# Gate projection in pieces between the recurrence's steps, PSUM and buffers laid out anew, 512 columns a matmul in the second half

## The chip, the cores and the metric

One of the eight cores of a Trainium2 chip runs the program. The metric is the device time of one execution in microseconds (us), the median of several runs.

## The reference, cut to what matters

One layer of a hybrid decoder: 1024 new tokens of width 1024 with zero initial state, and 8 samples of 8 tokens each that go on from stored states. `p = h @ w_in` is split into the queries, keys, values and output gates of eight heads, and o of each head is gated before the output projection:

```python
qa, ka, va, ga, lra, qb, fb, ib, gb = jnp.split(p, idx, axis=-1)
# per chunk of 32 tokens, bi = cumsum(log_a):
q_in, k_in = qi * exp(bi), ki * exp(-bi)
att = where(mask, q_in @ k_in.T, 0)
o = q_in @ S + att @ vi
S = exp(b_last) * S + (ki * exp(b_last - bi)).T @ vi
# after the recurrence:
oa = head_rmsnorm(oa, onorm_a) * silu(ga)        # group B: gb
x = x + concat(oa, ob) @ w_o
x = x + (silu(h2 @ w1) * (h2 @ w3)) @ w2         # h2 = RMSNorm(x)
```

Outputs are the normed tokens and the new states. `ga` and `gb`, 1024 columns together, are the output gates' projection; nothing needs it before `o` is gated.

## The kernel before

All products run as three matmuls of split float32 (`three`, L1530 to L1534: high by high, low by high, high by low), into the one PSUM tensor `ps` of 8 banks of 512 columns. The 1024 tokens are done in two halves of 512 (`h` = 0, 1); the first half has the 64 sample tokens with it.

Within a half the order on the tensor engine (PE) is fixed by hand:

1. Ten units of 256 projected columns, channels on the partitions (`A_UNITS`): queries, keys, forget gates, and, as the last four, the output gates. A unit is 2 channel tiles x 2 token chunks (256 columns, the second 320 with the samples) x 8 x `three`. ScalarE (ACT) and VectorE (DVE) empty the banks (`evacuate`).
2. A narrow unit for the low-rank gate, then four units of values (`token_major`, and L1707 to L1711 for the last one). ACT applies sigmoid and silu here, silu to all output gates too (L853), and GpSimd (POOL) scales these (L471).
3. The recurrence: four steps `c` of 128 tokens (four chunks of 32 each). PE: transposes of the decayed keys (L1733), scores of eight heads (L1748 to L1753), key-value products (L1763), sums of squares of the step before (`sums`, L1720), and o (L1789, L1791). Around it ACT takes exponentials (`exps`, `exp_d`), copies the transposed keys (L889) and o (`copy_o`) and takes the inverse roots (`rstd`, L751, L753); DVE makes the decayed queries and keys (`prep`, L1135 to L1147), masks the scores, adds to the state (`update_state`, L1179) and norms o; POOL makes decay factors, `k_st` and `q_st` (L512, L519) and multiplies o by its gates (`gate`, L483). The buffers `q_in`, `k_in`, `k_out`, `q_st`, `q_64`, `k_64` are double; transposed keys, key-value products, sums, scores and o lie in different banks (`kT_bank`, 4 and 5, 2 and 3, 0 and 1, 6 and 7).
4. In the first half the samples' scores, transposes and o (L1774 to L1822), which is full of matmuls of 8 columns.
5. Four units of the output projection (`O_UNITS`), tile by tile, in the first half with the samples' state products (`sample_piece`, L1849) between the tiles, then the next stage's transposes.

Each weight unit is loaded by the SP queue into one buffer `raw0`, rounded by ACT (`split_hi`, L634) and the rest taken by DVE (`split_lo`, L1033), in that order on those queues; two slots of `whi` and `wlo` hold two units. After both halves comes the feed-forward part (11 groups), which the change leaves as it is. Every engine works through its instructions in the order written; semaphores are the only links.

Of the kernel before, what the change touches and what calls it, by code (L numbers as in the profile page):

```python
# [11 lines left out]
P = 128  # L27
# [16 lines left out]
CH = 32  # L44
# [8 lines left out]
A_UNITS, V_UNITS, O_UNITS = 10, 4, 4  # L53
# [13 lines left out]
C_M8 = C_M32 + SLOTS * SC  # L67
C_SMASK = C_M8 + SLOTS * NS
C_BMASK = C_SMASK + NS
C_ALL = C_BMASK + SB  # L70

# [31 lines left out]
S_PLACES = [[0, 2, 1, 3], [4, 5, 6, 7]]  # L103

# [11 lines left out]
def build(nc, x_prompt, x_sample, state_gla, state_hgrn, wstream_a, wstream_l, wstream_b, wstream_f,  # L116
          consts, pvec, w_a2, norm_final,
          y_prompt, y_sample, new_gla_p, new_hgrn_p, new_gla_s, new_hgrn_s):
    with ExitStack() as ctx:
# [39 lines left out]
        fac = tensor(mix, "fac", [P, 2, SLOTS, 4 + 4 + 2 + 2 + 1 + 4])  # L159
        hscope = ExitStack()  # L160
# [6 lines left out]
        tscope = ExitStack()  # L167
        q_in, k_in, k_out, q_st, q_64, k_64 = [], [], [], [], [], []

        for j in (1, 0):  # L170
            for name, bufs, width in (("q_in", q_in, SC), ("k_in", k_in, SC), ("k_out", k_out, SC),
                                      ("q_st", q_st, SC), ("q_64", q_64, SC // 2), ("k_64", k_64, SC // 2)):
                bufs.insert(0, tensor(tscope, f"{name}{j}", [P, SLOTS, width]))
            if j == 1:
                kT_st = tensor(tscope, "kT_st", [P, SLOTS, SC])
            else:
                k_st = tensor(tscope, "k_st", [P, SLOTS, SC])
        tscope.close()
# [20 lines left out]
        tensor(ffn, "f_gap", [P, 1616])  # L199
# [9 lines left out]
        s_state = x_res[:, 0:SLOTS, :].rearrange("p s (b v) -> p s b v", b=SB)  # L209

# [20 lines left out]
        m8 = con[:, C_M8:C_M8 + SLOTS * NS]  # L231
# [15 lines left out]
        h_lo_used = sem("h_lo_used")  # L247
# [16 lines left out]
        silu_done, sig_done, f_done, lnf_done, k_done = (  # L264
            sem("silu_done"), sem("sigmoid_done"), sem("forget_done"), sem("log_forget_done"), sem("k_done"))
        az_done, aze_done, azl_done, zm_done, la_done = (
            sem("abs_z_done"), sem("exp_abs_z"), sem("ln1p_done"), sem("min_z_done"), sem("log_alpha_done"))
        la2_done, b_done, g_done, qs_done = sem("log_decay_done"), sem("cumsum_done"), sem("gate_scaled"), sem("q_scaled")
# [9 lines left out]
        on_dve, og_pool, og_dve = sem("o_normed"), sem("o_gated"), sem("last_o_gated")  # L278
# [26 lines left out]
        def _(sp):  # L305
# [44 lines left out]

            def load_o(u0, r):
                load_unit(u0 + O0_UNIT + r, wstream_b[V_UNITS + r])

            for h in range(2):
                u0 = h * HALF_UNITS
                for r in range(O0_UNIT):
# [9 lines left out]
                    elif r == L_UNIT:  # L366
                        load_unit(u, wstream_l, L_SIZE)
                    else:
                        load_unit(u, wstream_b[r - V0_UNIT])
# [1686 lines left out]
```

## Time and profile before

| | us |
|---|---|
| median of 3 runs | 1487.27 |
| lowest, highest | 1478.19, 1488.52 |
| the profiled execution, its span | 1480.2 |
| PE busy in it | 1458.5 |
| DVE, ACT, POOL busy | 629.2, 361.6, 104.6 |

The page gives no other time of the profiled execution than its span, from the first to the last instruction. An engine's busy time is the time in which at least one of its instructions runs; matmuls overlap, so that a busy PE says nothing of how densely it is filled.

### The profile page before, as it was taken

Reading aid. Unit: us, or ns where it says so; the run is one execution under the profiler, and the core shown is the slowest. Engines: PE = TensorE matmul, PEld = TensorE weight load, DVE = VectorE, ACT = ScalarE, POOL = GpSimd, SP = SyncE. Lnnn points to the kernel's source line nnn. Section 1 sums busy time; section 2 is a strip of 40 time slices with the busy share of each in tenths; the row PEclk is TensorE's granted clock in tenths of the full one; section 3 lists DMA queues with packets and bytes.
Section 4 is the critical chain, followed back from the end, with each engine's and each line's share of the span. In section 5 each row is a group of like instructions: output and inputs, shape, how many; then the busy total and the mean of one; then the engine's idle time right before and its main releaser. Section 6 shows DMA issues by size and latency. Waiting matters only on the chain.

```text
span 1480.2 us, 21856 instructions
## 1 busy us (share of the span) xinstructions
PE 1458.5 (99%) x9390; PEld 1361.1 (92%) x9390; DVE 629.2 (43%) x963; ACT 361.6 (24%) x520; POOL 104.6 (7%) x123
## 2 busy tenths in 40 slices
PE   7999999999999999999999999999999999999997
PEld 7999987899999997799999999999999898989896
DVE  5322357546322356565343433334342525252526
ACT  5222534431221443455101010101010111111114
POOL 0000433200000063200000000000000000000000
PEclk9999988879999996899999999999999999999999
DMA  4621201225222210022101111110101010101003
GB/s 173 171 85 60 86 29 58 70 69 177 86 85 89 85 58 29 1 97 72 58 29 57 32 54 56 51 61 29 57 28 57 28 57 28 57 28 57 28 1 121
DMA packets 28114, 94.54 MB, mean 64 GB/s; under 512 B 2176, under 2 KB 15648, under 8 KB 19232
## 3 DMA queue, kind: packets, MB, share of 16 engines
q1 hardware_dynamic: 28064, 93.81, 18.0%
q8 instruction: 39, 0.64, 0.2%
q14 instruction: 11, 0.09, 0.0%
HBM read 85.81 MB, written 8.00 MB: 63 GB/s over the span
## 4 chain that ended last, share of the span: by engine, by line
PE 96%; DVE 2%; ACT 1%; issue 1%; POOL 0%; DMA 0%; DVEq 0%; SPq 0%; ACTq 0%; POOLq 0%
PE ps L1532 26%; PE ps L1533 26%; PE ps L1534 26%; PE ps L1748 2%; PE ps L1763 2%; PE ps L1791 1%; PE ps L1789 1%; PE ps L1753 1%; PE ps L1720 1%; PE ps L1751 1%; PE ps L1849 1%; PE ps L1822 1%; PE ps L1539 1%; PE ps L1540 1%; PE ps L1570 1%
## 5 line engine op out<-in xcount | busy, mean ns | idle before, releaser
L1532 PE MATMUL ps<-f_hi,whi 128*128 128x384 f32 (+1 forms) x1056 | 347.9, 329 | 0.6 <-DVE f_lo L1067 0.6
L1533 PE MATMUL ps<-f_lo,whi 128*128 128x384 f32 (+1 forms) x1056 | 347.7, 329 | 0.0
L1534 PE MATMUL ps<-f_hi,wlo 128*128 128x384 f32 (+1 forms) x1056 | 347.6, 329 | 0.0
L1457 DVE TENSOR_TENSOR gated<-gated,ps 128x384 f32<-128x384 f32 (+1 forms) x66 | 35.1, 532 | 402.7 <-ACT gated L953 402.7
L1532 PEld LDWEIGHTS ps<-f_hi,whi 128*128 128x128 f32 x1056 | 198.4, 188 | 1.1 <-issue 0.8
L1533 PEld LDWEIGHTS ps<-f_lo,whi 128*128 128x128 f32 x1056 | 198.4, 188 | 0.5
L1534 PEld LDWEIGHTS ps<-f_hi,wlo 128*128 128x128 f32 x1056 | 198.4, 188 | 0.0
L953 ACT ACTIVATE gated<-ps 128x384 f32<-128x384 f32 (+1 forms) x66 | 31.3, 474 | 667.9 <-PE ps L1534 667.9
L1532 PE MATMUL ps<-h_hi,whi 128*128 128x256 f32 (+1 forms) x624 | 180.2, 289 | 0.5 <-DVE h_lo L1067 0.4
L1534 PE MATMUL ps<-h_hi,wlo 128*128 128x256 f32 (+1 forms) x624 | 179.8, 288 | 0.0
L1533 PE MATMUL ps<-h_lo,whi 128*128 128x256 f32 (+1 forms) x624 | 179.7, 288 | 0.0
L1488 DVE TENSOR_TENSOR x_res<-ps,x_res 128x512 f32<-128x512 f32 x198 | 132.6, 688 | 63.8 <-PE ps L1534 63.8
L1533 PE MATMUL ps<-wlo,g_hi 128*128 128x512 f32 x352 | 137.2, 390 | 0.0
L1532 PE MATMUL ps<-whi,g_hi 128*128 128x512 f32 x352 | 137.1, 390 | 0.0
L1534 PE MATMUL ps<-whi,g_lo 128*128 128x512 f32 x352 | 137.0, 389 | 0.0
L1532 PEld LDWEIGHTS ps<-h_hi,whi 128*128 128x128 f32 x624 | 117.6, 188 | 1.1 <-DVE h_lo L1067 0.7
L1533 PEld LDWEIGHTS ps<-h_lo,whi 128*128 128x128 f32 x624 | 117.6, 189 | 0.0
L1534 PEld LDWEIGHTS ps<-h_hi,wlo 128*128 128x128 f32 x624 | 117.6, 188 | 0.0
L1534 PEld LDWEIGHTS ps<-whi,g_lo 128*128 128x128 f32 x352 | 66.1, 188 | 13.9
L1532 PEld LDWEIGHTS ps<-whi,g_hi 128*128 128x128 f32 x352 | 66.1, 188 | 13.5
L1533 PEld LDWEIGHTS ps<-wlo,g_hi 128*128 128x128 f32 x352 | 66.1, 188 | 13.3
L1532 PE MATMUL ps<-whi,pr_main 128*128 128x256 f32 x256 | 75.3, 294 | 0.7 <-DVE pr_main L1091 0.7
(270 smaller groups left out, 2164.4 us busy)
## 6 DMA issues: line engine op xcount, KB each, us to landing
raw<-in_wstream_f SPq DMA_DIRECT2D x33, 1024.0 KB, 4.8
raw<-in_wstream_a SPq DMA_DIRECT2D x19, 1024.0 KB, 4.8
raw<-in_wstream_b SPq DMA_DIRECT2D x16, 1024.0 KB, 4.7
x_res<-in_x_prompt SPq DMA_DIRECT2D x12, 512.0 KB, 5.7
out_y_prompt<-x_res SPq DMA_DIRECT2D x7, 512.0 KB, 2.6
x_res<-in_state_hgrn SPq DMA_DIRECT2D x4, 512.0 KB, 8.7
val<-in_x_prompt SPq DMA_DIRECT2D x4, 512.0 KB, 5.4
out_new_hgrn_s<-x_res SPq DMA_DIRECT2D x4, 512.0 KB, 4.7
```

Source lines behind the costliest of these rows:

```text
L953: nc.scalar.activation(gated[:, st % 2, 0:w], ps[:, 2 * (st % 2), 0:w], ACT.Silu).then_inc(silu_f, 1)
L1457: nc.vector.tensor_tensor(gated[:, s, 0:w], gated[:, s, 0:w], ps[:, 2 * s + 1, 0:w], ALU.mult).then_inc(gm_done, 1)
L1488: nc.vector.tensor_tensor(x, ps[:, 4 + m % 4, :], x, ALU.add).then_inc(y_dve, 1)
L1532: nc.tensor.matmul(out, a_hi, b_hi, start=first, stop=False)
L1533: nc.tensor.matmul(out, a_hi, b_lo, start=False, stop=False)
L1534: return nc.tensor.matmul(out, a_lo, b_hi, start=False, stop=last)
L1539: nc.tensor.matmul(out, a, b_hi, start=first, stop=False)
L1540: return nc.tensor.matmul(out, a, b_lo, start=False, stop=last)
L1570: last = nc.tensor.transpose(ps[:, bank, j * P:(j + 1) * P], scratch[:, k // 4, (k % 4) * P:(k % 4 + 1) * P], ident)
L1720: nc.tensor.matmul(ps[:, 2 + g, :].rearrange("p (n t) -> p n t", n=4), ones, sum_place(C, g), start=True, stop=True).then_inc(ss_pe, 1)
L1748: nc.tensor.matmul(ps[:, g, o:o + SC], k_in[j][r, slot, :], q_in[j][r, slot, :], start=True, stop=True)
L1763: last = nc.tensor.matmul(ps[lo:lo + kw, bank, at * V:(at + 1) * V], kT_st[:, slot, lo:lo + kw], val[:, c, n * V:(n + 1) * V], start=True, ...
```

## The change: what it does

The output gates' four units leave the first part and become units of their own (`G_UNITS`) after the values; the output projection's follow them. They are cut into pieces of one channel tile and one chunk (24 matmuls), and `G_PIECES[h][c]` says how many pieces stand at the four places of step `c`: before the transposes (0), before the scores (1), before o (2), after o (3). A finished tile is read from PSUM by ACT in three passes (exp, ln, exp: a sigmoid) and by DVE in one (projection x gain x sigmoid); after a unit's second tile both split the weights of the unit after the next. DVE, no longer POOL, multiplies o by the gates. Transposed keys, key-value products and sums now share banks 2 and 3, scores and o banks 0 and 1; banks 4 to 7 are the gates'. `e_pos`, `e_neg`, `k_out`, `q_64`, `k_64` are single, in rows of `x_res`, and queries and keys are decayed in place. Tiles of the output projection (`o_tile`) fill the last step. In the second half the first part and the gates have matmuls of 512 columns. On SP the reloads of `x` move behind the last scores.

```diff
-A_UNITS, V_UNITS, O_UNITS = 10, 4, 4
+A_UNITS, V_UNITS, G_UNITS, O_UNITS = 6, 4, 4, 4
 L_UNIT = A_UNITS
 L_SIZE = KT_D * RANK2
 V0_UNIT = L_UNIT + 1
-O0_UNIT = V0_UNIT + V_UNITS
+G0_UNIT = V0_UNIT + V_UNITS
+O0_UNIT = G0_UNIT + G_UNITS
 HALF_UNITS = O0_UNIT + O_UNITS
 F0_UNIT = 2 * HALF_UNITS
-A_TILES = 2 * A_UNITS
+A_TILES = 2 * (A_UNITS + G_UNITS)
...
+G_COLS = [[(0, 256), (256, 256 + NS)], [(0, HALF)]]
+G_PIECES = [[(2, 2, 2, 1), (1, 2, 2, 1), (1, 1, 1, 0), (0, 0, 0, 0)],
+            [(1, 1, 1, 0), (1, 1, 1, 0), (1, 0, 1, 0), (0, 0, 0, 0)]]
+def g_pieces(h, c, at):
+    done = sum(sum(G_PIECES[h][m]) for m in range(c)) + sum(G_PIECES[h][c][:at])
+    return range(done, done + G_PIECES[h][c][at])
+def g_piece(h, n):
+    q = n % len(G_COLS[h])
+    g, ft = divmod(n // len(G_COLS[h]), 2)
+    return g, ft, q
+def g_bank(h, g, ft, q):
+    return 4 + 2 * ft + q if h == 0 else (6, 4)[g % 2] + ft
+def o_bank(h, r):
+    return (4, 0)[r % 2] if h == 0 else (4, 6)[r % 2]
...
+        work = [x_res[:, first:first + 3, :].rearrange("p a d -> p (a d)") for first in (6, 0)]
+        def work_part(first, width):
+            return [w[:, first:first + SLOTS * width].rearrange("p (s t) -> p s t", s=SLOTS) for w in work]
+        e_pos, e_neg, k_out = work_part(0, SC), work_part(SLOTS * SC, SC), work_part(2 * SLOTS * SC, SC)
+        q_64, k_64 = work_part(3 * SLOTS * SC, SC // 2), work_part(3 * SLOTS * SC + SLOTS * SC // 2, SC // 2)
...
+                sp.wait_ge(att_pe, 2 * (u_chunks(h)))
+                sp.wait_ge(pool_k, u_chunks(h))
                 if h == 0:
-                    sp.wait_ge(la_done, 1)
                     reload_x([2, 3])
+                    sp.dma_start(x_res[0:NS, 8, :], x_sample).then_inc(xr_ld, 16)
...
+                factors(C0)
+                decay_k(C0)
+                for c in range(NSC):
+                    if c + 1 < NSC:
+                        factors(C0 + c + 1)
+                    decay_q(C0 + c)
+                    if h == 0 and c == NSC - 1:
+                        pool.wait_ge(on_dve, 4)
+                        nc.gpsimd.memset(s_att, 0.0)
+                        nc.gpsimd.memset(sq_pair, 0.0).then_inc(s_zero, 1)
+                    if c + 1 < NSC:
+                        decay_k(C0 + c + 1)
...
+            def gate_tiles(h, c, at):
+                last_q = len(G_COLS[h]) - 1
+                for n in g_pieces(h, c, at):
+                    g, ft, q = g_piece(h, n)
+                    if q < last_q:
+                        continue
+                    m = 2 * G_UNITS * h + 2 * g + ft + 1
+                    u = HALF_UNITS * h + G0_UNIT + g
+                    if ft == 0:
+                        act.wait_ge(gp_pe, G_UNITS * h + g + 1)
+                    else:
+                        act.wait_ge(used, u + 1)
+                    bank = g_bank(h, g, ft, 0)
+                    src = (ps[:, bank:bank + 2, 0:256].rearrange("p q (c t) -> p q c t", c=2) if h == 0
+                           else ps[:, bank, :].rearrange("p (q c t) -> p q c t", q=2, c=2))
+                    tile = p_main[:, :, GT + 2 * g + ft, :].rearrange("p (q c) t -> p q c t", q=2)
+                    nc.scalar.activation(tile, src, ACT.Exp, scale=-1.0).then_inc(ge_act, 1)
+                    act.wait_ge(ge_act, m)
+                    nc.scalar.activation(tile, tile, ACT.Ln, bias=ones[:, 0:1]).then_inc(gn_act, 1)
+                    act.wait_ge(gn_act, m)
+                    nc.scalar.activation(tile, tile, ACT.Exp, scale=-1.0).then_inc(gs_act, 1)
+                    if ft == 1:
+                        split_hi(u + 2)
...
                 for c in range(NSC):
                     C = C0 + c
-                    if c + 1 < NSC:
-                        exps(C + 1)
+                    if c >= 1:
+                        rstd_main(C - 1)
+                    gate_tiles(h, c, 0)
                     act.wait_ge(kt_pe, C + 1)
                     if C >= 1:
                         act.wait_ge(kv_pe, C)
-                    if c == 0:
-                        act.wait_ge(used, u0 + O0_UNIT)
-                    nc.scalar.activation(kT_st[:, 0:4, :], ps[:, kT_bank(c), :].rearrange("p (s t) -> p s t", s=4), ACT.Copy)
-                    nc.scalar.activation(kT_st[:, 4:6, :], ps[:, kT_bank(c) + 1, 0:256].rearrange("p (s t) -> p s t", s=2),
+                    nc.scalar.activation(kT_st[:, 0:4, :], ps[:, 2, :].rearrange("p (s t) -> p s t", s=4), ACT.Copy)
+                    nc.scalar.activation(kT_st[:, 4:6, :], ps[:, 3, 0:256].rearrange("p (s t) -> p s t", s=2),
                                          ACT.Copy).then_inc(kt_act, 1)
                     if c + 1 < NSC:
+                        exps(C + 1)
+                    gate_tiles(h, c, 1)
+                    if c + 1 < NSC:
                         exp_d(C + 1)
+                    else:
+                        out_hi(C0)
+                        out_hi(C0 + 1)
...
+                    dve.wait_ge(gs_act, m)
+                    if h == 0:
+                        nc.vector.tensor_copy(p_samp[:, GT + 2 * g + ft, :], ps[:, bank + 1, 256:256 + NS])
+                    last = nc.vector.scalar_tensor_tensor(out=tile, in0=src, scalar=gain, in1=tile,
+                                                          op0=ALU.mult, op1=ALU.mult)
+                    last.then_inc(gt_dve, 1)
+                    if ft == 1:
+                        dve.sem_inc(ev_v, 1)
+                        split_lo(u + 2)
...
                 for c in range(NSC):
                     C = C0 + c
                     sample = (h == 0 and c == NSC - 1)
+                    gate_tiles(h, c, 0)
+                    if c >= 1:
+                        norm_o(C - 1)
+                    gate_tiles(h, c, 1)
+                    if c == NSC - 1:
+                        gate_o(C0)
+                        gate_o(C0 + 1)
...
+                    gate_tiles(h, c, 2)
                     if c + 1 < NSC:
                         prep(C + 1)
+                    else:
+                        out_lo(C0)
+                        out_lo(C0 + 1)
...
                     update_state(C)
-                    if c == 0:
-                        cumsum(2)
-                        split_lo(u0 + O0_UNIT)
-                    if c == 1:
-                        cumsum(3)
-                        if bc:
-                            cumsum(NSC)
-                    if c >= 2:
-                        out_lo(C - 2)
-                dve.wait_ge(o_act, 2 * (C0 + NSC))
-                dve.wait_ge(g_done, h + 1)
-                o = p_main[:, NSC - 1, 0:NH, :]
-                nc.vector.tensor_tensor(o, o, p_main[:, NSC - 1, GT:GT + NH, :], ALU.mult).then_inc(og_dve, 1)
+                    if c + 2 < NSC:
+                        cumsum(c + 2)
+                    gate_tiles(h, c, 3)
...
+                def gates(c, at):
+                    for n in g_pieces(h, c, at):
+                        g, ft, q = g_piece(h, n)
+                        u = u0 + G0_UNIT + g
+                        s = slot_of(u)
+                        if ft == 0 and q == 0:
+                            pe.wait_ge(lo_done, u + 1)
+                        if h == 0 and g == 0:
+                            pe.wait_ge(ev_a, 2 + act_copies_before(u - 1))
+                            pe.wait_ge(ev_v, u + 1)
+                        elif h == 0:
+                            pe.wait_ge(gt_dve, 2 * (g - 1) + ft + 1)
+                        elif g < 2:
+                            pe.wait_ge(ev_a, 2 + act_copies_before(u0 + G0_UNIT))
+                            pe.wait_ge(ev_v, u0 + G0_UNIT + 2)
+                        else:
+                            pe.wait_ge(gt_dve, 2 * G_UNITS + 2 * (g - 2) + ft + 1)
+                        w_hi = whi[s][:].rearrange("p (k n) -> p k n", k=KT_D)
+                        w_lo = wlo[s][:].rearrange("p (k n) -> p k n", k=KT_D)
+                        a = slice(ft * P, (ft + 1) * P)
+                        col, w = G_COLS[h][q]
                         for k in range(KT_D):
-                            if low:
-                                last = nc.tensor.matmul(o, h_lo[:, k, a], w_hi[:, k],
-                                                        start=(k == 0 and t % 2 == 0), stop=False)
-                            else:
-                                nc.tensor.matmul(o, h_hi[:, k, a], w_hi[:, k], start=False, stop=False)
-                                last = nc.tensor.matmul(o, h_hi[:, k, a], w_lo[:, k], start=False,
-                                                        stop=(k == KT_D - 1 and (t % 2 == 1 or t == 4)))
-                    last.then_inc(h_lo_used if low else used, 1)
+                            last = three(ps[:, g_bank(h, g, ft, q), 0:w], w_hi[:, k, a], w_lo[:, k, a],
+                                         h_hi[:, k, col:col + w], h_lo[:, k, col:col + w], k == 0, k == KT_D - 1)
+                        if q == len(G_COLS[h]) - 1:
+                            last.then_inc(used if ft else gp_pe, 1)
...
                 def sums(C):
+                    pe.wait_ge(st_done, C + 1)
...
+                    gates(c, 0)
                     pe.wait_ge(pool_k, C + 1)
-                    if c >= 2:
-                        pe.wait_ge(ln_act, 2 * (C - 1))
+                    if c == 0:
+                        pe.wait_ge(ev_a, 2 + act_copies_before(u0 + G0_UNIT))
+                        pe.wait_ge(ev_v, u0 + G0_UNIT + 2)
+                    else:
+                        pe.wait_ge(ln_act, 2 * C)
...
+                    gates(c, 1)
                     pe.wait_ge(prep_done, C + 1)
...
+                    gates(c, 2)
+                    if c == NSC - 1:
+                        o_tile(0, 0)
                     pe.wait_ge(pool_q, C + 1)
                     if C == 0:
                         pe.wait_ge(zero_state, 1)
+                    else:
+                        pe.wait_ge(st_done, C)
...
+                    gates(c, 3)
+                    if c == NSC - 1:
+                        o_tile(0, 1)
+                    sums(C)
...
+                if h == 0:
+                    sample_piece(0)
+                    sample_piece(1)
+                    pe.wait_ge(s_osq, 2)
+                    for g in range(2):
+                        last = nc.tensor.matmul(
+                            ps[:, g, 4 * NS:8 * NS].rearrange("p (n t) -> p n t", n=4),
+                            ones, sum_place(0, g, True), start=True, stop=True)
+                    last.then_inc(s_ss, 1)
+                    o_tile(0, 3)
+                    for m in range(2, 4):
+                        sample_piece(m)
+                    o_tile(0, 4)
+                    for m in range(4, 6):
+                        sample_piece(m)
+                    m = 6
+                    for t in range(5):
+                        o_tile(1, t)
+                        for _ in range(S_PIECES[1][t]):
+                            sample_piece(m)
+                            m += 1
+                    pe.wait_ge(s_upd, 2 * SLOTS)
+                else:
+                    pe.wait_ge(ln_act, 4 * NSC)
+                    for t in range(3):
+                        o_tile(1, t)
+                    o_tile(0, 3)
+                    o_tile(1, 3)
+                    turn(2, 0)
+                    turn(2, 1)
```

## Rows read from the trace of the kernel before

**Rows 1.** The page: busy us, share, instructions of engines; granted PE clock, slices.

```profile
PE 1458.5 (99%) x9390; PEld 1361.1 (92%) x9390; DVE 629.2 (43%) x963; ACT 361.6 (24%) x520; POOL 104.6 (7%) x123
...
PEclk9999988879999996899999999999999999999999
```

**Rows 2.** Windows: from:to and length in us, busy us (xinstructions) by engine, PEclk.

```profile
208.90:286.30 77.40, 76.84 (x510) 57.18 (x507) 46.00 (x68) 31.05 (x56) 25.10 (x39) 0.80 0.08 28
...
383.00:496.00 113.00, 113.00 (x955) 113.00 (x954) 33.09 (x34) 25.21 (x29) 0.29 (x1) 1.00 0.24 85
...
550.80:629.80 79.00, 78.62 (x490) 57.75 (x491) 42.93 (x61) 29.91 (x51) 25.32 (x38) 0.78 0.04 14
...
733.00:748.00 15.00, 15.00 (x68) 12.40 (x67) 10.75 (x17) 3.40 (x2) 0.00 (x0) 1.00 0.20 70
```

**Rows 3.** Waits of PE: line, what ended it: total us, times, longest.

```profile
PE ps L1733 <- POOL k_st L512: 1.5, 1, 1.5
```

**Rows 4.** Windows at half clock, columns as in group 2: three, and their sum.

```profile
553.42:570.49 17.07, 17.07 (x85) 12.90 (x84) 6.35 (x7) 1.09 (x2) 4.50 (x8) 0.50 0.00 1
...
597.80:601.21 3.41, 3.41 (x22) 2.79 (x23) 2.18 (x3) 0.00 (x0) 0.00 (x0) 0.50 0.02 5
...
1475.02:1480.20 5.18, 0.00 (x0) 0.00 (x0) 1.77 (x4) 0.51 (x3) 0.00 (x0) 0.50 0.62 202
...
sum 90.51, PE 85.33 PEld 66.74 DVE 35.96 ACT 11.93 POOL 12.35; mean PE 8.53 PEld 6.67 DVE 3.60 ACT 1.19 POOL 1.24
```

**Rows 5.** Timeline of PE in one step: start us, us, operation, count.

```profile
591.65 0.48 PE L1748 MATMUL ps<-q_in,k_in 64*128 64x128 f32 x2
...
601.44 1.02 PE L1720 MATMUL ps<-p_main,con 128*128 128x512 f32 x2
...
603.25 0.49 PE L1789 MATMUL ps<-q_st,state 64*128 64x128 f32 x2
...
608.28 0.82 PE L1733 MATMUL ps<-con,k_st 128*128 128x128 f32 x6
```

**Rows 6.** Timeline of ACT there: a weight split, one inverse root.

```profile
573.35 1.91 ACT L634 ACTIVATE whi<-raw 128x2048 fp32r<-128x2048 f32 x1
...
602.50 0.69 ACT L751 ACTIVATE p_main<-ps,small 128x512 f32<-128x512 f32 x1 [4.80 <-PE ps L1720]
...
603.22 0.63 ACT L753 ACTIVATE p_main<-p_main 128x512 f32<-128x512 f32 x1
```

**Rows 7.** Groups of DVE: count, busy us, mean ns of one, idle before.

```profile
L1033 DVE TENSOR_TENSOR wlo<-raw,whi 128x2048 fp32r<-128x2048 f32 x17 | 38.8, 2285 | 22.0 <-ACT whi L634 22.0
...
L1067 DVE SCALAR_TENSOR_TENSOR f_lo<-ps,pv,f_hi 128x512 fp32r<-128x512 f32 x16 | 11.4, 747 | 11.2 <-ACT f_hi L700 11.2
```

**Rows 8.** Timelines of DVE and POOL there: prep, state update, decayed keys.

```profile
599.65 0.94 DVE L1135 TENSOR_TENSOR q_in<-q_in,p_main 128x768 f32<-128x768 f32 x1
...
602.37 0.56 DVE L1145 TENSOR_TENSOR q<-q_in,fac 128x384 f32<-128x384 f32 x1
...
602.84 1.85 DVE L1147 TENSOR_TENSOR k<-k_out,fac 128x384 f32<-128x384 f32 x1
...
608.54 1.64 DVE L1179 SCALAR_TENSOR_TENSOR state<-state,fac,ps 128x128 f32<-128x128 f32 x6 [1.35 <-issue]
...
602.46 1.81 POOL L512 TENSOR_TENSOR k_st<-k_out,fac 128x768 f32<-128x768 f32 x1 [4.67 <-issue]
```

**Rows 9.** Timelines of ACT, PE, DVE: samples' sums, state product, gated o's low part.

```profile
318.24 0.47 ACT L751 ACTIVATE p_samp<-ps,small 128x256 f32<-128x256 f32 x1 [7.17 <-PE ps L1894]
...
318.13 1.16 PE L1849 MATMUL ps<-val,p_main 64*128 64x128 f32 x8
...
326.70 0.68 DVE L1416 TENSOR_TENSOR pr_att<-p_samp,pr_att 128x512 fp32r<-128x512 f32 x1
```

**Rows 10.** Timeline of DVE: the last value unit's evacuation, second half.

```profile
549.45 0.72 DVE L1259 COPY val<-ps 128x256 f32<-128x256 f32 x2
```

**Rows 11.** The page: DMA issues xcount, KB each, median us to landing.

```profile
x_res<-in_x_prompt SPq DMA_DIRECT2D x12, 512.0 KB, 5.7
```

More of the change, by code:

```diff
@@ L847, in _ @@
                 for part in parts:
[L848 removed]
+                    nc.scalar.activation(part, part, ACT.Silu)
                 values(0)
                 split_after(1)
[L851 to L853 removed]
                 values(1)
@@ L873, in _ @@
                 values(2)
+                split_after(3)
                 C0 = NSC * h
@@ L1319, in _ @@
                 values(2)
+                split_lo(u0 + G0_UNIT)
+                if bc:
+                    cumsum(NSC)
                 dve.wait_ge(qs_done, h + 1)
@@ L1392, in _ @@
                     s_mask(1)
-                dve.wait_ge(og_dve, h + 1)
                 norm_o(C0 + NSC - 1)
+                gate_o(C0 + NSC - 1)
+                if h == 0:
+                    dve.wait_ge(att_pe, 2 * NSC)
+                    nc.vector.memset(x_res[NS:P, 8, :], 0.0)
+                    dve.wait_ge(sg_act, 3)
+                    for g in range(G_UNITS):
+                        a, col = GT + 2 * g, (V_ONA, V_ONB)[g % 2]
+                        tiles = p_samp[:, a:a + 2, :]
+                        last = nc.vector.scalar_tensor_tensor(
+                            out=tiles, in0=tiles, scalar=pv[:, col:col + 1], in1=s_gate[:, 2 * g:2 * g + 2, :],
+                            op0=ALU.mult, op1=ALU.mult)
+                    last.then_inc(sg_dve, 1)
+                out_lo(C0 + NSC - 1)
                 m = 0
@@ L1651, in _ @@
                 w = whi[s][:, 0:L_SIZE].rearrange("p (k n) -> p k n", k=KT_D)
-                for q, (col, width) in enumerate(chunks):
+                for q, (col, width) in enumerate([(0, 256), (256, 256 + half(h))]):
                     for k in range(KT_D):
@@ L1765, in _ @@
                     last.then_inc(kv_pe, 1)
-                    if c >= 1:
-                        sums(C - 1)
-                    if h == 0 and c == NSC - 1:
-                        pe.wait_ge(s_prep, 1)
-                        pe.wait_ge(att_dve, 2 * NSC)
-                        for m, n in enumerate(ORDER):
-                            slot, lo, kw = head_place(n)
-                            last = nc.tensor.matmul(ps[0:NS, m // 4, (m % 4) * NS:(m % 4 + 1) * NS],
-                                                    sk_in[lo:lo + kw, slot, :], sq_in[lo:lo + kw, slot, :],
-                                                    start=True, stop=True)
-                        last.then_inc(s_att_pe, 1)
+                    gates(c, 2)
+                    if c == NSC - 1:
+                        o_tile(0, 0)
                     pe.wait_ge(pool_q, C + 1)
@@ L1901, in _ @@
+                for r in range(2, O_UNITS):
+                    turns = turns_at(h, r)
+                    for t in range(len(half_tiles(h))):
+                        o_tile(r, t)
                         if t < 4 and turns[t] is not None:
```

407 lines of the change are left out of this document (187 added, 220 removed).

## The prediction

> **What bounds the kernel now.** I read the page's busy times first. The tensor engine (PE) is busy for 1458.5 of 1480.2 us and no other engine for half of that [rows 1], so the time is PE's work plus PE's waits, and an edit counts only if it shortens the one or lengthens the other. The list of PE's waits is next to empty: within the halves the largest is 1.5 us, once, at the transposes [rows 3]. The reader is to see in it that the recurrence, a chain between five engines, is hidden completely: while DVE makes the next step's decayed keys, PE does sums and o of the step before.
>
> The clock row is the second view. It is 9 nearly everywhere and falls to 6 to 8 in two places, the recurrences [rows 1]. In the windows they run at a mean of 0.80 and 0.78 while PE is busy for 76.84 of 77.40 and 78.62 of 79.00 us [rows 2]. So nothing waits there, yet PE works at the lower of its two levels (1.2 against 2.4 GHz) for 85.33 us in nine stretches, 3.41 to 17.07 us long [rows 4]. This is all there is to win: half of it, 42.7 us, if no stretch were left. The timeline of one step shows what stands in it: scores and key-value products from 591.65 to 601.44, sums for 1.81, o for 5.03 (603.25 to 608.28) and transposes [rows 5]; a stretch at half clock began inside the scores (597.80 [rows 4]), with PE busy.
>
> **The change, part by part**, against the profiled span of 1480.2 us, which is 7.1 us (0.5%) under the median of 1487.27.
>
> *512 columns.* In the second half 6 units x 4 tiles of 256 columns and the gates' 4 x 4, 24 matmuls each, are 960 matmuls, now 480 of twice the width. At full clock a 256-column matmul costs 113.00 us / 953.5 = 118.5 ns and one of 512 columns 15.00 us / 66.3 = 226 to 227 (whole matmuls inside each window) [rows 2]. A pair saves 10 ns: **-4.8 us**. The Trainium skill, "TensorE: Matmul & The Clock Gate", section "Back-to-back issue gap", gives a lone matmul a gap of N/2.4 + 2.5 ns, by which a pair would save 2.5 ns, and this part would give an estimated 1.2 us; the rows have more overhead per matmul, and I keep them. The gates' 384 tile-wise matmuls of the first half cost the same wherever they stand.
>
> *A new wait at the sums.* Transposed keys, key-value products and sums now share two banks, so `sums(C)` waits for `update_state(C)`, and it stands at the end of its own step. On DVE the update stands behind `gate_tiles(c, 2)` and `prep(C+1)`. Count from t, the end of the pieces before o. ACT's three passes take 0.69 + 0.63 + 0.63 with small gaps, 2.1 [rows 6]; DVE's product over 128 x 512 from PSUM 0.75 [rows 7]; prep 5.04 (599.65 to 604.69) and the update 1.64 [rows 8]: t + 9.6. Where the finished tile completes a unit, `split_hi` (1.91 [rows 6]) and `split_lo` (2.29 [rows 7]) are queued ahead of prep instead of the product: t + 13.0. PE has o, 5.03, and in steps 0 and 1 of the first half one piece, 24 x 118.5 ns = 2.84. So the waits are 1.8, 5.1 and 8.0 us in the first half (splits in steps 1 and 2) and 4.6, 8.0 and 8.0 in the second: **+35.5**. In the fourth step an output tile and no prep stand there; I take 0. Behind the waiting sums PE has the next step's gates, transposes and scores queued; nothing can pass them.
>
> Prep's last operation took 1.85 us, its twin of the same shape before it 0.56, while POOL made `k_st` from 602.46 on [rows 8]. POOL still does that at this point, so I keep 5.04; with 0.56 instead each chain is 1.3 shorter and the waits sum to 27.7, which is this term's lower bound. The Trainium skill, "SBUF — State Buffer", section "SBUF: two separate sides", says that a DVE operation with two SBUF inputs is locked out while a GpSimd one holds the shared port; row and rule agree, and it speaks for the higher value.
>
> *Transposes behind the inverse roots.* They now wait for both `Ln` of the step before, the second of which ends 1.2 us after the sums (Ln, Exp, Ln from 602.50 on, against 603.25 [rows 5, 6]). A piece at place 0 covers this, except in the last step: 2 x 1.2 = **+2.4** (0 if the output tiles' order leaves the sums early).
>
> *Samples.* From the samples' sums to the low part of their gated o 9.1 us passed (318.24 to 327.38 [rows 9]). PE will have one output tile (2.84) and two state products (1.16 each [rows 9]) in between: **+4.0**, between 0 and 6.3.
>
> *Taken at nothing.* The gates start only when the last values are evacuated, 0.72 us [rows 10], in place of the 1.5 at the transposes [rows 3]; without that exchange it costs 0.7 a half. DVE's product of o and gates replaces POOL's; its cover is PE's next scores, except in what is counted above. ACT's silu and POOL's scaling of the gates go; neither held PE. On SP the reloads of `x` move behind the last scores: 512 KB landed in 5.7 us [rows 11], and their reader comes after three output tiles of 2.84 and o; without that cover it costs up to 5.7 once a half. Weight loads keep their order.
>
> *The clock*, which no row of before prices for this order: at best all 42.7 us return. At worst each of the six waits adds 6.8 us at half clock (twice the shortest stretch), half of it lost: 20.5 us. I take 0: dense pieces should cut a long stretch (17.07 [rows 4]) to the shortest, (17.07 - 3.41) / 2 = 6.8 gained, and the four longer waits add one of the shortest each, 4 x 3.41 / 2 = 6.8 lost.
>
> Sum: -4.8 + 35.5 + 2.4 + 4.0 = +37.1, a profiled span of 1517 and, 7.1 higher, a median of **1524**. With the lower bounds of the terms 1510, with the samples at 6.3 and a few us of clock 1535.
>
> **Rivals.**
>
> *The waits are as forecast, but dense pieces hold the clock* (the side of no loss). Everything at full clock gives -42.7, with one stretch of 3.41 left for each of the eight score blocks -29: 1482 to 1495. For it: the pieces are the 256-column work that ran at 1.00 [rows 2]. Against: PE was busy throughout before, and the clock fell inside the scores, which stay in one piece [rows 4, 5].
>
> *The waits are short*, because the pieces' tiles are read sooner or prep ends sooner than the update's other condition. It decides where the chain falls from 9.6 or 13.0 to the 5.03 of o; then only the update itself, 1.64 and a signal, shows in the four steps without a piece behind o: -4.8 + 6.8 + 2.4 + 0 to 4.0, 1492 to 1496, no measurable change. Against: DVE's order is written out, and the evacuation cannot start before t. Nothing in the trace makes prep 5 us shorter.
>
> *Both*: -4.8 + 6.8 + 2.4 - 42.7 to -29 and the samples, 1449 to 1467, faster. This is what would hold if pieces really cover the chain.
>
> *The waits also lower the clock.* Where PE had ended its work, the clock stood at .50 [rows 4]; six waits with 6.8 us of half clock behind each give 20.5 more, 1545. Against: PE's few short waits show no such fall, and the scores behind the wait run in a lowered stretch anyway.
>
> **Numbers.** Forecast 0.58; clock held 0.11; short waits 0.10; both 0.11; lowered clock 0.10. A change of under 1%, 15 us, cannot be told from none here. Forecast and lowered clock are slower: 0.68; the first two rivals lie inside 1%: 0.21; both together is faster: 0.11. The forecast's own range is 1510 to 1535. The range for 8 in 10 reaches from the first rival's 1482 to 1548, a little past the lowered clock, and leaves out the case of both and the tails.
>
> **What would show it.** PE's waits should have a row at the sums released by DVE's update of the state, six waits of 1.8 to 8.0 us and 30 to 36 in all; transposes waiting for ACT's Ln twice about 1.2; the samples' output tile waiting about 4 for DVE. On DVE, prep should begin behind the gate product or the split, and the update right behind prep. 512-column matmuls in the second half's first part should lie 227 ns apart. The sum over stretches at half clock should stay near 85 us of PE. It is wrong if the sums wait under 10 us in all (prep was not late), or if the recurrences show a clock of 1.0 (pieces hold it), or if the waits are there and PE's busy time fell by more than the 5 us of the wide matmuls and the clock's share.

## The result, and the profile after

The changed kernel takes 1536.89 us (median; 1533.92 to 1539.81), the kernel before in the same series 1482.73 (1478.16 to 1488.52): a ratio of 1.0363, 95% interval 1.0318 to 1.0409. It is slower, inside the range for 8 in 10 (1482 to 1548), but 2 us above the forecast's own range (1510 to 1535) and 13 us above its time of 1524. The profiled execution spans 1537.8 us, 57.6 more than that of before. Ratios here leave disturbed executions out, so they are not the quotients of the medians.

The page of the changed kernel, in the columns of [rows 1]:

```profile
PE 1477.2 (96%) x8910; PEld 1350.7 (88%) x8910; DVE 644.3 (42%) x971; ACT 381.4 (25%) x542; POOL 62.2 (4%) x105
...
PEclk9999988778999988769999999999999999999999
```

PE was busy for 1458.5 of 1480.2 us, 21.7 idle; now it is idle for 60.6. So 38.9 of the 57.6 us are new waits and 18.7 are more busy time, although PE does the same products in 480 instructions fewer. The clock row is low in the same two places, and over more slices.

PE's waits in the changed kernel (line, what ended it: total, times, longest; L1836 is `sums`, L1883 the transposes, L1647 the samples' output tile):

```profile
PE ps L1836 <- DVE state L1272: 33.5, 6, 7.6
...
PE ps L1647 <- DVE pr_att L1524: 3.2, 1, 3.2
...
PE ps L1883 <- ACT b_main L800: 1.7, 2, 0.9
```

These three are 38.4 us, nearly all of the new idle time; before, the largest wait in the halves was the 1.5 us of [rows 3]. Where a wait comes from stands in DVE's timeline of one step, the second of the second half (start, length):

```profile
607.51 0.75 DVE L1246 SCALAR_TENSOR_TENSOR p_main<-ps,pv,p_main 128x512 f32<-128x512 f32 x1 [8.54 <-ACT p_main L793]
...
609.31 2.29 DVE L1093 TENSOR_TENSOR wlo<-raw,whi 128x2048 fp32r<-128x2048 f32 x1 [1.05 <-ACT whi L658]
...
611.52 0.95 DVE L1195 TENSOR_TENSOR p_main<-x_res,p_main 128x768 f32<-128x768 f32 x1
...
614.72 1.84 DVE L1207 TENSOR_TENSOR x_res<-x_res,fac 128x384 f32<-128x384 f32 x1
...
616.49 1.63 DVE L1272 SCALAR_TENSOR_TENSOR state<-state,fac,ps 128x128 f32<-128x128 f32 x6
```

The gate product ends at 608.26, the split of a weight unit comes next, prep begins only at 611.52 and ends at 616.56, and the state's update follows it directly. PE in the same step: the pieces' last matmul, and the sums, with the wait before them.

```profile
605.03 0.40 PE L1642 MATMUL ps<-h_hi,wlo 128*128 128x512 f32 x1
...
618.17 2.07 PE L1836 MATMUL ps<-p_main,con 128*128 128x512 f32 x2 [7.62 <-DVE state L1272]
...
620.04 1.91 PE L1836 MATMUL ps<-b_main,con 128*128 128x512 f32 x2
```

From the end of the pieces, 605.4, to the sums 12.7 us pass. The reader is also to see how long the sums take: two matmuls of 512 columns in 2.07 and 1.91 us, against 1.02 for two in [rows 5]. They run at half clock behind the wait.

Five of the fourteen stretches at half clock with PE work, and the sum over all fourteen, in the columns of [rows 2]:

```profile
241.81:248.64 6.83, 5.40 (x11) 3.34 (x12) 3.04 (x7) 2.63 (x4) 0.00 (x0) 0.50 0.00 1
...
279.36:286.19 6.83, 3.78 (x4) 1.18 (x4) 3.28 (x8) 1.39 (x3) 0.92 (x1) 0.50 0.00 0
...
572.90:576.32 3.42, 3.30 (x5) 1.51 (x5) 1.74 (x2) 1.15 (x2) 0.00 (x0) 0.50 0.00 0
...
613.87:624.11 10.24, 5.94 (x10) 3.38 (x11) 5.88 (x10) 2.63 (x4) 1.80 (x1) 0.50 0.18 78
...
654.83:678.72 23.89, 18.91 (x90) 12.51 (x90) 10.97 (x16) 5.61 (x8) 3.29 (x2) 0.50 0.06 19
...
sum 139.96, PE 125.17 PEld 97.39 DVE 58.28 ACT 27.45 POOL 17.23; mean PE 8.94 PEld 6.96 DVE 4.16 ACT 1.96 POOL 1.23
```

These five began while PE waited for the sums' bank (in the fourth, PE's last matmul before 613.87 ended at 610.55, the next started at 618.17), one in each of the waits of 4.3 to 7.6 us; in the one of 1.6 us none began. Another began in the samples' wait of 3.2, one in the samples' small matmuls, and seven inside scores, as all eight outside the samples did before. The sum of PE work at half clock is 125.2 us, against 85.3 before [rows 4].

### The profile page after: what moved, and what is told of

Same layout as the page of the kernel before. It is cut to its first block, busy times and chain, and to the rows that moved or that the text cites. A ratio compares the mean times of both kernels' runs of the same rounds, so it can differ in the third digit from the quotient of the medians.

```text
span 1537.8 us, 20804 instructions
## 1 busy us (share of the span) xinstructions
PE 1477.2 (96%) x8910; PEld 1350.7 (88%) x8910; DVE 644.3 (42%) x971; ACT 381.4 (25%) x542; POOL 62.2 (4%) x105
## 4 chain that ended last, share of the span: by engine, by line
PE 90%; DVE 5%; ACT 2%; issue 2%; DMA 1%; SPq 0%; DVEq 0%; ACTq 0%
PE ps L1640 26%; PE ps L1641 25%; PE ps L1642 25%; PE ps L1896 2%; PE ps L1836 1%; PE ps L1908 1%; PE ps L1900 1%; PE ps L1993 1%; PE ps L1647 1%; PE ps L1898 1%; PE ps L1648 1%; PE ps L1974 1%; ACT whi L658 1%; DVE x_res L1207 1%; DVE state L1272 1%
## 5 line engine op out<-in xcount | busy, mean ns | idle before, releaser
L1640 PE MATMUL ps<-h_hi,whi 128*128 128x320 f32 (+2 forms) x464 | 160.4, 346 | 1.4 <-DVE val L1354 0.9
L1641 PE MATMUL ps<-h_lo,whi 128*128 128x320 f32 (+2 forms) x464 | 155.5, 335 | 0.0
L1642 PE MATMUL ps<-h_hi,wlo 128*128 128x320 f32 (+2 forms) x464 | 155.2, 334 | 0.0
L1640 PEld LDWEIGHTS ps<-h_hi,whi 128*128 128x128 f32 x464 | 90.1, 194 | 11.2 <-issue 3.2
L1641 PEld LDWEIGHTS ps<-h_lo,whi 128*128 128x128 f32 x464 | 89.6, 193 | 8.8 <-issue 1.7
L1642 PEld LDWEIGHTS ps<-h_hi,wlo 128*128 128x128 f32 x464 | 89.1, 192 | 7.6
L1640 PE MATMUL ps<-whi,h_hi 128*128 128x256 f32 (+1 forms) x288 | 81.5, 283 | 0.4 <-DVE wlo L1093 0.4
L1642 PE MATMUL ps<-whi,h_lo 128*128 128x256 f32 (+1 forms) x288 | 81.2, 282 | 0.0
L1641 PE MATMUL ps<-wlo,h_hi 128*128 128x256 f32 (+1 forms) x288 | 81.0, 281 | 0.0
```

Source lines behind the costliest of these rows:

```text
L1640: nc.tensor.matmul(out, a_hi, b_hi, start=first, stop=False)
L1641: nc.tensor.matmul(out, a_hi, b_lo, start=False, stop=False)
L1642: return nc.tensor.matmul(out, a_lo, b_hi, start=False, stop=last)
```

## The experiments

All are built on the changed kernel but e3_wide_alone. Each ratio is to the kernel before, run on the same chip.

**e1_update_first.** Is the wait DVE's order, and is the lower clock the wait's doing? PE's instructions and their order are untouched.

```diff
-                    gate_tiles(h, c, 2)
                     if c + 1 < NSC:
                         prep(C + 1)
...
                     update_state(C)
+                    gate_tiles(h, c, 2)
```

> The changed kernel with one move: on DVE, the product of the piece that stands before o comes behind the state's update, no longer ahead of prep. Theory (the sums' 33.5 us of waits are DVE's chain product, prep, update; and half-clock PE time rose from 85 to 125 us because of these waits): the sums wait only for the update behind o, four times about 1.8 us, 7 in all, so -26; half-clock PE time goes back to about 85 us, another -20: about 1491 us. Rival 1 (the clock fell more because of the new order of the matmuls, not because PE waited): the waits go, half-clock time stays near 125: about 1511. Rival 2 (the sums really wait for ACT's copies of o): no change of more than 5 us.

Measured: 1497.3 us, 6 above the expected 1491, ratio 1.0103 (1.0071 to 1.0135); profiled span 1493.1. Its waits, the same lines as above:

```profile
PE ps L1836 <- DVE state L1272: 7.2, 4, 1.8
...
PE ps L1883 <- ACT b_main L800: 2.5, 2, 1.3
```

Four waits of at most 1.8 us, 7.2 in all, as the theory had it: 33.5 - 7.2 = 26.3 us gone by one line moved on DVE. Its longest stretch at half clock and the sum over its ten:

```profile
304.36:328.25 23.89, 23.89 (x108) 23.28 (x108) 5.13 (x14) 3.49 (x9) 0.00 (x0) 0.50 0.01 1
...
sum 85.33, PE 84.45 PEld 72.78 DVE 38.72 ACT 8.54 POOL 12.67; mean PE 8.44 PEld 7.28 DVE 3.87 ACT 0.85 POOL 1.27
```

The sum is 84.4, that of the kernel before. The same matmuls in the same order spent 40.7 us less at half clock once PE no longer waited so long, and the page's busy time is 18.4 us lower than the changed kernel's:

```profile
PE 1458.8 (98%) x8910; PEld 1340.5 (90%) x8910; DVE 644.4 (43%) x971; ACT 381.0 (26%) x542; POOL 62.3 (4%) x105
```

Both rivals fall, and not by this one profile alone: the mean granted clock was 0.967 to 0.971 in all ten executions of this kernel and 0.953 to 0.956 in all four of the changed one. The waits cost twice: their own length, and about half of the time at half clock that they bring.

**e7_banks_alone.** The other half of the cause: banks 2 and 3, which the sums share with the key-value products that the state's update reads. DVE's order stays as changed; the sums of three steps go to the banks of scores and o, where ACT has read o by then, and stand behind the next piece. Bank and place move together here.

```diff
+def sum_bank(C):
+    return 2 if C % NSC == NSC - 1 else 0
...
                 def sums(C):
-                    pe.wait_ge(st_done, C + 1)
+                    if sum_bank(C):
+                        pe.wait_ge(st_done, C + 1)
...
                     gates(c, 0)
+                    if c >= 1:
+                        sums(C - 1)
                     pe.wait_ge(pool_k, C + 1)
...
-                        pe.wait_ge(ln_act, 2 * C)
+                        pe.wait_ge(st_done, C)
```

> Of e2_sums_apart only the part on PE: sums of the first three steps in the banks of scores and o, behind the next step's first piece; DVE's order as in the changed kernel (product and split ahead of prep and update). The transposes then wait for the update. Theory (the chain of 9.6 us without and 13.0 with a split, from the end of the pieces before o): against it PE has o 5.03, the sums 1.9, and the pieces behind o and at the next step's start (2.84 each, 5.45 of 512 columns). Waits at the transposes: first half 0, 0.4, 6.1, second half 0, 0.6, 6.1, about 13 us in all, and half-clock PE time between e2_sums_apart's 87 and the changed kernel's 125: about 1487 + 13 + 5 = 1505 us. Rival (the shared banks alone make the loss, DVE's order none): as e2_sums_apart, 1487. Rival (DVE's order alone): as the changed kernel, above 1530.

Measured: 1501.33 us, ratio 1.0101 (1.0068 to 1.0134), span 1500.6. The transposes (L1889) now wait for the update, and the sum over the stretches at half clock:

```profile
PE ps L1889 <- DVE state L1275: 9.2, 3, 4.4
```

```profile
sum 98.98, PE 96.40 PEld 79.18 DVE 43.17 ACT 12.99 POOL 14.39; mean PE 9.64 PEld 7.92 DVE 4.32 ACT 1.30 POOL 1.44
```

Three waits, 9.2 us, the longest 4.4 where 6.1 was expected: in the two steps without a piece in between the sums had already waited 1.2 us for ACT's squares, and about half a us remains unexplained. Either edit alone, this one or DVE's order, takes most of the loss away, so the loss needed both: a chain behind the pieces, and sums that wait for its end. How much of this edit's gain is the bank's and how much the later place's is not told apart.

**e2_sums_apart.** Both edits together.

> The move of e1_update_first, and the sums of the first three steps lie in the banks of scores and o and stand behind the next step's first piece, so that only the transposes wait for the update. Theory: the six waits at the sums (33.5 us) and the two at the transposes (1.7) fall to under 3 us together, half-clock time goes back to 85 or below: 1537 - 34 - 20 = about 1483, no slower than before. Rival 1 (order, not waits, lowers the clock): about 1503. Rival 2 (another wait takes their place, the scores on ACT's Ln or the sums on ACT's squares): 1 to 2 us a step, some 8 in all, 1490.

Measured: 1486.9 us, ratio 1.0034 (1.0005 to 1.0063), span 1487.4, 87.2 us of PE work at half clock. What is left of the waits:

```profile
PE ps L1840 <- ACT p_main L820: 2.3, 2, 1.2
...
PE ps L1650 <- DVE pr_att L1527: 3.2, 1, 3.2
```

No wait for the update remains; the sums wait twice 1.2 us for ACT's squares (the second rival, in the two steps without a piece behind o) and the samples' tile 3.2. With its waits gone the changed order is still not faster than the kernel before: the gate pieces between the steps alone gave nothing back. Eight of its ten stretches at half clock begin inside scores, as before. One of them shows what the lower clock costs there; it begins at 566.64, between two heads of one shape (first matmuls of three heads):

```profile
565.79 0.48 PE L1902 MATMUL ps<-p_main 64*128 64x128 f32 x2
...
566.64 0.79 PE L1902 MATMUL ps<-p_main 64*128 64x128 f32 x2
...
568.01 0.79 PE L1902 MATMUL ps<-p_main 128*128 128x128 f32 x2
```

A head took 0.85 us at full clock and 1.37 at half, not 1.70: here a us at half clock loses 0.38, less than the half that the two sums of 512 columns lose (1.02 against 2.07).

**e5_spread.** Can the pieces hold the clock, if they stand inside the scores and not around them? On top of e2_sums_apart.

```diff
-                    gates(c, 1)
+                    between = gates_by(c, 1, 2)      # yields behind every three()
+                    share = KT_D * (G_PIECES[h][c][1] + G_PIECES[h][c][2]) // NH
...
                             last = nc.tensor.matmul(ps[0:64, g, o + 64:o + SC], k_64[h][r, slot, :], ...)
+                            for _ in range(share):
+                                next(between, None)
...
-                    gates(c, 2)
+                    for _ in between:
+                        pass
```

> e2_sums_apart with the pieces of the places before the scores and before o spread between the eight heads of the scores (2 to 4 groups of three matmuls behind each head), everything else alike. Theory (the clock falls in the scores because they are 7 us of small matmuls in one piece): with dense matmuls between the heads the stretches at half clock that began inside scores go, some 50 us of half-clock time, 25 us less than e2_sums_apart. Rival (it falls wherever so many small matmuls come, spread or not): within 5 us of e2_sums_apart, with at least six stretches at half clock inside the scores.

Measured: 1478.08 us, ratio 0.9975 (0.9943 to 1.0006), span 1471.0. Page, then three of its four stretches at half clock and their sum:

```profile
PE 1443.6 (98%) x8910; PEld 1324.6 (90%) x8910; DVE 643.8 (44%) x971; ACT 379.4 (26%) x542; POOL 62.2 (4%) x105
...
PEclk9999999969999999999999999999999999999999
```

```profile
266.37:273.19 6.82, 6.82 (x40) 5.10 (x40) 3.38 (x4) 2.52 (x5) 2.20 (x3) 0.50 0.25 84
...
297.09:317.57 20.48, 20.48 (x92) 19.87 (x92) 4.53 (x12) 3.82 (x9) 0.00 (x0) 0.50 0.03 7
...
604.28:611.11 6.83, 6.83 (x44) 5.22 (x44) 2.94 (x4) 1.35 (x2) 1.49 (x1) 0.50 0.13 34
...
sum 37.55, PE 37.36 PEld 33.42 DVE 10.99 ACT 8.70 POOL 3.69; mean PE 9.34 PEld 8.35 DVE 2.75 ACT 2.17 POOL 0.92
```

Half-clock work falls from 87.2 to 37.4 us, the 50 that were expected. Of the stretches that began inside scores two are left, and they lie in the fourth steps, which have no pieces to spread; the third is the samples'. Busy time fell by 16.5 us against e2_sums_apart, not by half of 49.8 (24.9). At the scores' rate of 0.38 it would be an estimated 19; the other 2 to 3 us are not settled. The profile flatters the edit: it caught the shortest of ten executions, whose mean granted clocks were 0.979 to 0.986, against 0.968 to 0.975 for e2_sums_apart. The medians are 8.8 us apart, where 25 were expected. So the cure is shown, but by the medians at a third of its forecast price.

**e6_best.** Pieces moved so that none of the sums follows o at once, and the samples' tile later.

```diff
-G_PIECES = [[(2, 2, 2, 1), (1, 2, 2, 1), (1, 1, 1, 0), (0, 0, 0, 0)],
-            [(1, 1, 1, 0), (1, 1, 1, 0), (1, 0, 1, 0), (0, 0, 0, 0)]]
+G_PIECES = [[(2, 2, 2, 0), (1, 3, 2, 0), (1, 1, 1, 0), (1, 0, 0, 0)],
+            [(1, 1, 0, 0), (1, 1, 1, 0), (1, 1, 0, 0), (1, 0, 0, 0)]]
...
+                    o_tile(1, 0)
                     o_tile(0, 4)
```

> e5_spread with two more moves: a piece at the start of every later step (pieces 2,2,2,0 / 1,3,2,0 / 1,1,1,0 / 1,0,0,0 in the first half, 1,1,0,0 / 1,1,1,0 / 1,1,0,0 / 1,0,0,0 in the second), so that the sums no longer follow o at once, and the samples' output tile behind the next unit's first tile. Theory: the waits of 2.4 us at the sums (for ACT's squares) and 3.2 at the samples' tile go, and half-clock time falls a little below 37 us: 1478 - 6 = 1472, 0.5% under the kernel before. Rival: the last gate unit ends later, its weight split and the gating of o on DVE then hold up the fourth step's scores or o: some 5 us of new waits, 1478 or more.

Measured: 1494.26 us, ratio 1.0047 (1.0018 to 1.0075). PE's new waits, at the first output tile (L1643) and at o for the masked scores (L1941):

```profile
PE ps L1643 <- DVE pr_main L1154: 8.1, 3, 4.6
...
PE ps L1941 <- DVE att L1221: 7.2, 2, 5.3
```

PE waits some 14 us more here than in e5_spread, whose row at the first output tile had 1.5 and which had none at o. The first row is the rival's: a last piece in the fourth step puts its unit's split and the gating of o in front of DVE's mask. The second lies in the first and third steps of the second half. Only one piece is left there to spread, it ends behind the eighth head and no longer behind the fourth, and its product, in the first step also its split, delay the mask. DVE, then PE, in the first step:

```profile
528.30 2.29 DVE L1096 TENSOR_TENSOR wlo<-raw,whi 128x2048 fp32r<-128x2048 f32 x1 [1.05 <-ACT whi L661]
530.51 1.32 DVE L1221 COPY_PREDICATED att<-con,ps 128x512 f32<-128x512 uint32 x2
```

```profile
531.38 0.76 PE L1941 MATMUL ps<-p_main,state 64*128 64x128 f32 x2 [5.28 <-DVE att L1221]
```

With the waits, PE's work at half clock rose to 65.6 us from 37.4. The 2.4 us at the sums did go, but they were the cheaper wait.

**e6b_sample_tile.** e5_spread with the second edit of e6_best alone.

> e5_spread (pieces as in the changed kernel) with the samples' output tile behind the next unit's first tile, 2.84 us later. Theory: its wait of 3.2 us falls to about 0.4, and the stretch at half clock behind it gets shorter: 3 us less than e5_spread, so about 0.4% under the kernel before (ratio 0.996). Rival (PE then waits elsewhere for the same chain, at the next unit's tile for the samples' Ln): no gain, ratio 0.9975.

Measured: 1470.71 us, ratio 0.9924 (0.9898 to 0.9951). This one beats both kernels: 0.8% under the kernel before. Its busy time, and what is left at the samples (L2009, a state product behind the output tile) and at the sums (L1845):

```profile
PE 1444.6 (98%) x8910; PEld 1326.4 (90%) x8910; DVE 643.8 (44%) x971; ACT 379.5 (26%) x542; POOL 62.3 (4%) x105
```

```profile
PE ps L2009 <- DVE p_main L1162: 0.9, 1, 0.9
...
PE ps L1845 <- ACT p_main L820: 2.4, 2, 1.2
```

The output tile no longer waits for its 3.2 us; 0.9 us came new at a state product behind it, not at the place that the rival named, and the span fell from 1471.0 to 1469.6. The ratios of the two kernels are further apart than that, but come from different chips, and their intervals overlap. That the stretch at half clock gets shorter the profiles don't show: 40.5 us of PE work here, 37.4 in the shortest execution of e5_spread.

**e8_sample_spread.** The same cure for the samples' small matmuls.

```diff
+                    between = o_tile_by(0, 3)        # yields behind every three()
                     for m, n in enumerate(S_PLACES[1]):
+                        if m:
+                            for _ in range(3):
+                                next(between, None)
...
-                    o_tile(0, 3)
...
                     o_tile(1, 0)
+                    o_tile(1, 1)
                     o_tile(0, 4)
```

(ACT's new order, the fourth step's gated o ahead of the samples' copies, is left out.)

> e6b_sample_tile with the fourth prompt tile of the first output unit spread in threes of its matmuls' groups between the last four heads of the samples' o (the matmuls of 8 columns), where the clock stood at half for 20.5 us; the second unit's second tile takes its old place, and ACT rounds the fourth step's gated o ahead of the samples' copies. Theory (as in the scores, dense matmuls between small ones hold the clock): the 20.5 us at half clock go; the 8-column matmuls took 3.1 to 3.5 us a head at either clock, so only the dense ones around gain: 2 to 4 us less than e6b_sample_tile. Rival (fourth step's gated o is not ready in the middle of the samples' o, PE waits there): 3 us or more slower than e6b_sample_tile.

Measured: 1476.64 us, ratio 0.9961 (0.9939 to 0.9984), 6 us slower than e6b_sample_tile on the same chip. The stretch at half clock there did not go, it grew from 23.89 to 34.14 us, with the spread tile inside it:

```profile
294.55:328.69 34.14, 34.14 (x153) 32.84 (x153) 9.77 (x28) 5.06 (x12) 1.27 (x1) 0.50 0.05 16
```

The theory missed. The rival's time came, but not its wait: PE did not wait there. The clock had fallen at 294.55, before the first of the spread groups (300.04), and three groups behind every 16 small matmuls did not bring it back; whether they would have held it, had they stood ahead of 294.55, is not tested. The expectation also misread a row: no head of 8-column matmuls ran at full clock from end to end in any run. At half clock a head's 16 took 3.53 us; in e3_wide_alone, where the clock fell in their middle, 2.39.

**e3_wide_alone.** The 512 columns by themselves, in the kernel before.

```diff
-                            for q, (col, w) in enumerate(chunks):
+                            for q, (col, w) in enumerate(chunks if h == 0 else [(0, HALF)]):
```

(Both evacuations of the second half read one bank of 512.)

> The kernel before with one part of the change alone: the ten units of the second half's first part in matmuls of 512 columns. Theory (118.5 ns for 256 columns, 226 to 227 for 512): 960 matmuls become 480, 4.8 us less, 0.3%. By a gap of N/2.4 + 2.5 ns (the Trainium skill, TensorE: Matmul & The Clock Gate, Back-to-back issue gap) it would be 1.2 us less. Rival: later tiles come whole, ACT and DVE empty them later and PE waits at a unit's start: 0 or slower.

Measured: 1487.43 us, ratio 1.0045 (1.0011 to 1.0080): not faster. PE's idle time is the same as before (21.8 us against 21.7), so the rival's wait did not come. PE has 92.2 us at half clock, 6.8 more than before: 20.5 more in the first half, whose code is the same in both, and 13.7 less in the second. The first stretch, and the sum:

```profile
213.83:247.97 34.14, 34.14 (x170) 25.83 (x169) 17.55 (x23) 7.28 (x11) 6.83 (x12) 0.50 0.16 62
...
sum 92.16, PE 92.16 PEld 70.88 DVE 40.70 ACT 16.07 POOL 12.02; mean PE 11.52 PEld 8.86 DVE 5.09 ACT 2.01 POOL 1.50
```

The first row is one stretch of 34 us; the kernel before has none over 20.5. Nor is it this execution alone: the mean granted clock was 0.959 to 0.967 in all twelve, against a median of 0.972 (0.962 to 0.977) for the executions of the kernel before that the ratio counts. Why an edit in the second half goes with a lower clock in the first is open, and it hides a term of a few us in the timing. The pitch is clear, though, and the same in the changed kernel, whose window in the second half's first part is:

```profile
423.00:480.00 57.00, 57.00 (x245) 45.84 (x244) 14.92 (x10) 12.13 (x10) 0.29 (x1) 1.00 0.25 90
```

57.00 us for 243 to 244 whole matmuls is 234 ns each.

## Why the prediction was right, and where it was not

**The new wait at the sums: right.** Forecast 35.5 us in six waits, measured 33.5 in six; step by step 1.6, 4.8, 7.6 and 4.3, 7.6, 7.6 against 1.8, 5.1, 8.0 and 4.6, 8.0, 8.0. The chain was there link by link. ACT's part of the step shown above:

```profile
605.47 0.60 ACT L789 ACTIVATE p_main<-ps 128x512 f32<-128x512 f32 x1 [5.62 <-PE ps L1642]
...
606.85 0.63 ACT L793 ACTIVATE p_main<-p_main 128x512 f32<-128x512 f32 x1
...
607.39 1.89 ACT L658 ACTIVATE whi<-raw 128x2048 fp32r<-128x2048 f32 x1
```

Three passes end at 607.48, the split's rounding takes 1.89, and DVE's rows show the rest: 12.7 us against 13.0. Prep's last operation still took 1.84 (614.72), so the bound of 27.7 was rightly not taken. e1_update_first and e7_banks_alone show the two conditions of the wait.

**The small terms: right.** Transposes behind Ln 1.7 us (2.4), the samples' tile 3.2 (4.0).

**512 columns: the term was mis-sized.** I took -4.8 us from a window of the feed-forward part [rows 2], 226 to 227 ns a matmul. In the stream that was changed it is 234, so a pair saves 2 x 118.5 - 234 = 3 ns and 480 pairs 1.4 us. The row was of the right width and of another stream. Here the Trainium skill, "TensorE: Matmul & The Clock Gate", section "Back-to-back issue gap", had the better figure: from its gap a pair saves an estimated 2.5 ns, which makes 1.2 us.

**The clock: the step that failed.** I set it to 0, with long stretches cut short as a gain against four waits as a loss. (The longest of the nine is the samples', 20.48 us, not 17.07 as I wrote there.) Nothing was cut short: the scores stayed in one piece, and e2_sums_apart, free of those waits, still has 87.2 us at half clock. The loss was larger than taken, 125.2 - 85.3 = 39.8 us of PE work, half of it 19.9. That is the rival "the waits also lower the clock", priced at 20.5; I gave it 0.10 and argued that the scores behind the wait run slowly anyway. In fact the sums behind the wait ran slowly too, and e1_update_first shows all of it to hang on the waits. The sign that I had set, a sum near 85 us at half clock, failed with it.

The sum with the measured terms: 33.5 + 1.7 + 3.2 - 1.4 + 19.9 = 56.9, of 57.6 us in the profile. The forecast had 37.1. Half is right for this loss: busy time rose by 18.7 us, by 20.1 without what the wide matmuls saved.

So the outcome is the case of that rival: its 1545 lies 8 us above the measured 1536.89, the forecast's 1524 lies 13 below. The direction came from the wait, as argued. That the time stayed inside the range is owed to the rivals, which had widened it. The forecast started from a median of 1487.27; the kernel before now has 1482.73, so measured by the change the miss is larger, 54 us against 37.

**The rivals of no loss.** "Dense pieces hold the clock" was wrong as the pieces stand and right once they stood between the heads (e5_spread). Even then, and without the long waits, e5_spread was no more than even with before, and the best kernel here, e6b_sample_tile, 0.8% faster. The 42.7 us that I called all there is to win were too high: in e5_spread PE worked 48.0 us less at half clock than before, and its busy time fell by 14.9. In scores the lower clock loses less than half (e2_sums_apart).

## What to carry to other kernels

Work put into a chain's gaps on one engine brings its own evacuation to the others; follow that evacuation in their written order, and look what shared banks make the first engine wait for. Count a wait of PE with what the clock loses around it. Price a wider matmul from the same stream, and a lower clock from the matmuls that stand in it. Dense matmuls inside a block of small ones held the clock in the scores, around the block they did not; in the samples' part it failed, so try it for each block.

## What was not expected of the hardware

A 512-column matmul took 234 ns in one stream and 227 in another at full clock; why is open. With the same instructions on PE, six waits of 1.6 to 7.6 us go with 125 us of its work at half clock, four of at most 1.8 with 84. At 241.81 and in four more places of the changed kernel the clock fell while PE only waited. Inside scores it fell with PE busy, in all eight blocks of the kernel before and of e2_sums_apart, and dense matmuls between the heads took six of these eight stretches away. A few of them between 8-column matmuls did not bring the clock back once it had fallen.
